# TensorE scores every expert for half the tokens of a PEER layer, and the second block runs in two pairs of tiles

**Profiler page.** How to read it: one execution, slowest core, us unless ns; L and a number is a source line. 1 busy time by engine, 2 the same in 40 slices (tenths; PEclk the granted TensorE clock), 3 DMA queues, 4 the chain that set the end, 5 groups by cost and what they waited for, 6 DMA issues and landing times. The chain is left out here.

```text
span 3016.1 us, 24315 instructions
## 1 busy us (share of the span) xinstructions
PE 2197.6 (73%) x8042; PEld 1333.1 (44%) x8042; DVE 1695.0 (56%) x3733; ACT 514.4 (17%) x1409; POOL 1269.6 (42%) x1041
## 2 busy tenths in 40 slices
PE   6997981155592594788682478979956598969988
PEld 3535861032342482433342247658423343436543
DVE  2512017968778767766577896765565854224200
ACT  1202000111210100122100452012001431004210
POOL 1000002466656666666666775664654633100000
PEclk9796996577595697899886558989978689988999
DMA  5210433698789899989889887999998879942466
GB/s 182 80 70 28 153 120 108 199 366 329 258 318 357 310 413 355 381 323 341 330 297 407 305 286 274 400 371 390 369 372 324 283 259 403 358 152 98 169 243 222
DMA packets 173485, 829.54 MB, mean 275 GB/s; under 512 B 20496, under 2 KB 21696, under 8 KB 155568
## 3 DMA queue, kind: packets, MB, share of 16 engines
q0 software_dynamic: 148464, 539.99, 48.9%
q1 hardware_dynamic: 21600, 283.19, 24.1%
q10 hardware_dynamic: 3296, 4.80, 0.5%
HBM read 825.81 MB, written 2.10 MB: 274 GB/s over the span
## 5 line engine op out<-in xcount | busy, mean ns | idle before, releaser
L326 POOL DMA_INDIRECT picks_rows<-peer_u_dram,expert x512 | 643.2, 1256 | 861.9 <-DVE expert L1545 481.2
L326 POOL DMA_INDIRECT picks_rows<-peer_v_dram,expert x512 | 618.5, 1208 | 479.5 <-DVE h L392 319.5
L386 DVE CUSTOM_DVE_ANT_0 picks_rows<-picks_rows,xn 128x1024 f32<-128x1024 f32 x512 | 611.5, 1222 | 184.5 <-DMA picks_rows<-peer_u_dram,expert 162.0
L392 DVE SCALAR_TENSOR_TENSOR h<-picks_rows,picks_weight,h 128x1024 f32<-128x1024 f32 x416 | 533.8, 1283 | 172.7 <-DMA picks_rows<-peer_v_dram,expert 98.2
L477 PE MATMUL psum<-weight_ring,hnT 128*128 128x512 f32 (+4 forms) x576 | 234.3, 568 | 15.5 <-DVE hnT L633 9.9
L1842 PE MATMUL psum<-weight_ring,aT 128*128 128x512 f32 x512 | 220.5, 593 | 2.3 <-ACT aT L2162 1.4
L415 PE MATMUL psum<-picks_rows,picks_diag 128*128 128x512 f32 x384 | 170.8, 605 | 19.1 <-ACT picks_diag L344 18.8
L477 PEld LDWEIGHTS psum<-weight_ring,hnT 128*128 128x128 f32 (+1 forms) x576 | 104.9, 184 | 143.8 <-issue 128.0
L1842 PEld LDWEIGHTS psum<-weight_ring,aT 128*128 128x128 f32 x512 | 97.0, 190 | 124.2 <-issue 121.0
L668 PE MATMUL psum<-identity_sb,n_scaled 128*128 128x128 f32 (+1 forms) x104 | 23.7, 408 | 157.1 <-DVE n_scaled L652 157.1
L477 PE MATMUL psum<-weight_ring,mergedT 128*128 128x512 f32 x256 | 115.9, 614 | 25.6 <-DVE mergedT L1267 24.2
(11 more groups left out here) (370 smaller groups left out, 2925.9 us busy)
## 6 DMA issues: line engine op xcount, KB each, us to landing
weight_ring<-slabs_dram SPq DMA_DIRECT2D x125, 2048.0 KB, 9.8
weight_ring<-slabs_dram SPq DMA_DIRECT2D x10, 1024.0 KB, 7.9
picks_rows<-peer_u_dram,expert POOLq DMA_INDIRECT x512, 7.2
picks_rows<-peer_v_dram,expert POOLq DMA_INDIRECT x512, 6.3
weight_ring<-slabs_dram SPq DMA_DIRECT2D x2, 1536.0 KB, 6.4
weight_ring<-slabs_dram SPq DMA_DIRECT2D x2, 1152.0 KB, 7.0
weight_ring<-slabs_dram SPq DMA_DIRECT2D x4, 576.0 KB, 5.9
weight_ring<-slabs_dram SPq DMA_DIRECT2D x4, 512.0 KB, 5.5
```

Source lines behind the costliest of these rows:

```text
L326: pool.indirect_dma_start(out=self.rows[:, n % GATHERS, :], out_offset=None, in_=table, in_offset=bass.IndirectOffsetOnAxis(ap=self.expert ...
L386: ins = nc.vector.tensor_tensor_reduce(out=row, in0=row, in1=self.x[t], scale=1.0, scalar=0.0, op0=ALU.mult, op1=ALU.add, accum_out=self.d ...
L392: ins = nc.vector.scalar_tensor_tensor(out=h, in0=row, scalar=self.weight[:, t % 2, k:k + 1], in1=h, op0=ALU.mult, op1=ALU.add)
```

**Old kernel.**

| what | value |
|---|---|
| measured, median of 3 runs | 3032.58 us (3027.8 to 3038.06) |
| profiled execution: its time, its span | 3017.4 us, 3016.1 us |
| TensorE busy, mean granted clock | 2197.6 us (73%), 0.821 |
| VectorE busy | 1695.0 us (56%) |
| GpSimd busy | 1269.6 us (42%) |
| moved by DMA | 829.54 MB, mean 275 GB/s |
| of it by the gathers' queue, by the weights' queue | 539.99 MB, 283.19 MB |

**Task.**

```python
    q = (x @ w_peer_q).reshape(T, PEER_HEADS, PEER_DQ)
    ...
    eidx = (e1 * PEER_NKEYS + e2).reshape(T, PEER_HEADS * PEER_TOPK)      # [512, 128] expert numbers
    gates = jax.nn.softmax(sc, axis=-1).reshape(T, PEER_HEADS * PEER_TOPK)
    ...
        act = jax.nn.gelu(jnp.einsum('td,tkd->tk', xt, peer_u[it]), approximate=False)
        return jnp.einsum('tk,tkd->td', gt * act, peer_v[it])             # peer_u, peer_v: [16384, 1024]
```

**Patch.** For tiles 2 and 3 no key rows are gathered. A new stage, `experts_stage`, takes the place of the choice stage of these tiles: TensorE multiplies the two tiles with the whole transposed key table in 32 slabs of 2 MB, ScalarE copies each 128x512 result out of PSUM and stores it to DRAM, and VectorE chooses the experts meanwhile. When all scores are stored, GpSimd gathers the picked scores, 256 indirect DMAs of one 4-byte number per partition, then the value rows of both tiles. All value rows are now added by VectorE, and TensorE adds none. The second block runs in two pairs of tiles, its shares of picks lie in the first pair's stages from the merge on, and weights come from the arrays as they are given, in rows of 2 KB, instead of packed slabs.

```diff
-SECOND = ((0, 2), (2, 3), (3, 4))
+SECOND = ((0, 2), (2, 4))
...
-BANKS = 6
-V_BANKS = (6, 7)
+BANKS = 8
...
-    "sel1": 24, "n1_1": 13, "lat_1": 13, "nq_1": 9, "nkv_1": 9, "up_1": 12, "qk_1": 16, "tq_1": 6, "tk_1": 5, "ma2_1": 26,
...
+    "ma3_1": 24, "rp_1": 31, "tr_1": 6, "re_1": 35, "rn_1": 8, "m1_1": 54, "mix_1": 15, "np_1": 14, "pq_1": 16,
+    "ex_1": 188, "m2_0": 70, "out2_0": 16, "n32_0": 4, "ff12_0": 84, "ff22_0": 78, "nf2_0": 4}
...
-def on_pe(t, k):
-
-    return t == 1 and k % 4 > 0
...
+def weight_plan(a):
+
+    def cols(w, c0, n, kt=KT, k0=0):
+        return w.rearrange("(k p) n -> p k n", p=P)[:, k0:k0 + kt, c0:c0 + n]
...
+        if first in SCORED:
+            one += [(("pu", c), a["peer_uT"][c], n) for c in range(SLABS)]
...
+    def issue_scored(self, pool, tiles, stored):
+
+
+        for signal in stored:
+            pool.wait_ge(*signal)
+        for t in tiles:
+            self.gather_scores(pool, t, range(PICKS))
+        while self.issued < self.end(tiles[-1]):
+            self.gather_row(pool)
...
+            pool.indirect_dma_start(
+                out=self.dots[:, t % 2, k:k + 1], out_offset=None, in_=self.scores[t],
+                in_offset=bass.IndirectOffsetOnAxis(ap=self.place[:, t, k:k + 1], axis=0),
+            ).then_inc(self.dots_landed[t], 16)
...
+def experts_stage(g, tag, names, tiles, xnT, pqT, room, tables, expert, place, gates):
...
+        def tensor(pe):
+            g.begin(pe)
+            for c, name in enumerate(names):
+                if c == 0:
+                    keys(pe, 0)
+                if c == next_keys and n > 1:
+                    keys(pe, 1)
+                w = g.w.view(name)
+                g.w.arrived(pe, name)
+                for j in range(n):
+                    i = n * c + j
+                    if i >= 4:
+                        pe.wait_ge(*s_copied.after(i - 3))
+                    for k in range(KT):
+                        mm = nc.tensor.matmul(bank(i), xnT[:, k, P * j:P * j + P], w[:, k, :], start=(k == 0), stop=(k == KT - 1))
+                    mm.then_inc(g.w.products_done, 1)
...
+        def scalar(act):
+            g.begin(act)
+            for c, name in enumerate(names):
+                for j, t in enumerate(tiles):
+                    i = n * c + j
+                    act.wait_ge(g.w.products_done, g.w.product(name, j))
+                    if i >= STAGES:
+
+                        act.wait_ge(*s_stored[i % STAGES].after(16 * (i // STAGES)))
+                    nc.scalar.copy(staged[:, i % STAGES, :], bank(i)).then_inc(s_copied.sem, 1)
+                    act.wait_ge(*s_copied.after(i + 1))
+                    rows = g.picks.scores[t].rearrange("(p e) o -> p (e o)", p=P)
+                    act.dma_start(rows[:, 512 * c:512 * c + 512], staged[:, i % STAGES, :]).then_inc(s_stored[i % STAGES].sem, 16)
+                g.picks.activate(act, g.picks.turns * c // SLABS)
...
+    g.picks.issue_scored(nc.gpsimd, tiles, [signal.after(0) for signal in s_stored])
```

More of the change, by code:

```diff
@@ L30 @@
 PICKS = PH * TOPK
+EXPERTS = PK * PK
+SLABS = EXPERTS // 512
 C_Q, C_KV, C_RQ, C_RK = 0, Q_LORA, Q_LORA + KV_LORA + MROPE, Q_LORA + KV_LORA + MROPE + RH * RDK
@@ L186, in linker @@
     return link
[L189 to L196, removed]
-        for b in range(2):
[L198 to L210, removed]
@@ L213, in weight_plan @@
[L213 to L233, removed]
+def weight_plan(a):
+    def cols(w, c0, n, kt=KT, k0=0):
+        return w.rearrange("(k p) n -> p k n", p=P)[:, k0:k0 + kt, c0:c0 + n]
+    plan = []
+    for run, (first, last) in enumerate(FIRST):
+        n = last - first
+        keys = n + (run == 0)
+        wide = 4 if n > 1 else 1
+        one = [("cq", cols(a["w_in"], C_Q, Q_LORA), n), ("ckv", cols(a["w_in"], C_KV, KV_LORA + MROPE), keys)]
+        one += [(("uq", b), cols(a["w_uq"], 384 * b, 384, 3), n) for b in range(2)]
+        one += [(("ukv", b), cols(a["w_ukv"], 512 * b, 512, 2), keys) for b in range(2)]
+        one += [(("rg", b), cols(a["w_in"], C_RG + 512 * b, 512), n) for b in range(2)]
+        one += [("rq", cols(a["w_in"], C_RQ, 512), n), ("rk", cols(a["w_in"], C_RK, 512), keys)]
+        one += [(("rv", b), cols(a["w_in"], C_RV + 512 * b, 512), keys) for b in range(2)]
+        for b in range(2):
+            one += [(("za", b), cols(a["w_in"], C_ZA + 512 * b, 512), wide), (("ya", b), cols(a["w_mla_out"], 512 * b, 512, 4), wide),
+                    (("zr", b), cols(a["w_in"], C_ZR + 512 * b, 512), wide), (("yr", b), cols(a["w_ret_out"], 512 * b, 512), wide)]
+        one += [(("mix", b), cols(a["w_mix_out"], 512 * b, 512), n) for b in range(2)]
+        one += [(("pq", b), cols(a["w_peer_q"], 512 * b, 512), wide) for b in range(2)]
+        if first in SCORED:
+            one += [(("pu", c), a["peer_uT"][c], n) for c in range(SLABS)]
+        plan += [((name, "first", run), view, products) for name, view, products in one]
+    for run, (first, last) in enumerate(SECOND):
+        n = last - first
+        wide = 4 if n > 1 else 1
+        two = [("u", cols(a["w_in2"], 0, 512), wide)]
+        two += [(("q", b), cols(a["w_in2"], E_Q + 512 * b, 512), n) for b in range(2)]
+        two += [("kcvc", a["w_kcvc"].rearrange("(k p) n -> p k n", p=P), wide), ("kv", cols(a["w_in2"], E_KS, 512), n),
+                ("gn", cols(a["w_in2"], E_GN, 3 * NH), n)]
+        two += [("ck1", a["w_ck1"], 1), ("cv1", a["w_cv1"], 1)]
+        for b in range(2):
+            two += [(("ga", b), cols(a["w_in2"], E_GM + 512 * b, 512), wide), (("yp", b), cols(a["w_proj_pool"], 512 * b, 512, 4), wide),
+                    (("gb", b), cols(a["w_in2"], E_GM + D + 512 * b, 512), wide), (("yn", b), cols(a["w_proj_nsa"], 512 * b, 512), wide)]
+        two += [(("out", b), cols(a["w_out"], 512 * b, 512), n) for b in range(2)]
+        two += [(("ff1", b), cols(a["w_ff1"], 512 * b, 512), wide) for b in range(D_FF // 512)]
+        two += [(("ff2", b, k), cols(a["w_ff2"], 512 * b, 512, KT, KT * k), n) for b in range(2) for k in range(4)]
+        plan += [((name, "second", run), view, products) for name, view, products in two]
@@ L278, with __init__ @@
 class Picks:
-    def __init__(self, g, ctx, peer_u, peer_v, expert, gates):
+    def __init__(self, g, ctx, peer_u, peer_v, scores, expert, place, gates):
         nc, self.g = g.nc, g
@@ L285, in __init__ @@
         sem = lambda name: nc.alloc_semaphore(name=f"picks_{name}")
-        self.expert, self.gates, self.x = expert, gates, [None] * NT
+        self.peer_u, self.peer_v, self.scores = peer_u, peer_v, scores
+        self.expert, self.place, self.gates, self.x = expert, place, gates, [None] * NT
         self.rows = sb("rows", [P, GATHERS, D])
-        self.diag = sb("diag", [P, DIAGS, P])
-        self.dots, self.active = sb("dots", [P, PICKS]), sb("active", [P, PICKS])
+        self.dots, self.active = sb("dots", [P, 2, PICKS]), sb("active", [P, PICKS])
         self.weight = sb("weight", [P, 2, PICKS])
         self.landed = [sem(f"landed{r}") for r in range(GATHERS)]
[L292 to L301, removed]
+        self.dots_landed = {t: sem(f"dots_landed{t}") for t in SCORED}
+        self.taken, self.expert_ready = sem("taken"), sem("expert_ready")
+        self.active_ready, self.weight_ready = sem("active_ready"), sem("weight_ready")
+        self.steps, self.values_at = [], []
+        for t in range(NT):
+            if t not in SCORED:
+                self.steps += [(t, "key", k) for k in range(PICKS)]
+            self.values_at.append(len(self.steps))
+            self.steps += [(t, "value", k) for k in range(PICKS)]
+        self.issued = self.used = self.activated = self.weights = self.finished = 0
         self.first = self.last = self.turn = self.turns = 0
-        self.activated = self.weights = self.finished = self.folded = 0
     def share(self, tag, turns):
@@ L309, in after, with end @@
     def after(self, turn):
-        turn = max(turn, 0)
         return self.first + (self.last - self.first) * min(turn, self.turns) // self.turns
-    def dve_done_by(self, n):
-        return self.owner[:n].count("dve")
+    def end(self, t):
+        return self.values_at[t] + PICKS
     def issue(self, pool, t):
-        self.known = 2 * PICKS * (t + 1)
         pool.wait_ge(self.expert_ready, t + 1)
[L321 to L325, removed]
-            pool.indirect_dma_start(
[L327 to L345, removed]
+        while self.issued < self.end(t):
+            self.gather_row(pool)
@@ new lines, in issue_scored, with gather_scores @@
+    def issue_scored(self, pool, tiles, stored):
[4 more added lines that the diff above has]
+        while self.issued < self.end(tiles[-1]):
+            self.gather_row(pool)
+    def gather_scores(self, pool, t, picks):
+        for k in picks:
+            if k == 0:
+                pool.wait_ge(self.expert_ready, t + 1)
+            if k == 0 and t >= 2:
+                pool.wait_ge(self.active_ready, t - 1)
```

(150 more changed lines are left out.)

133 lines of the change are left out of this document (121 added, 12 removed), and 6 rows, old and new, of the table SHARES.

**Outcome.** The edit cost 1.8% of the run time.

The changed kernel takes 3084.18 us (median; 3073.32 to 3095.2) beside 3035.32 us for the kernel before on the same chip: a ratio of 1.0181, 95% interval 1.0154 to 1.0208. The profiled executions have spans of 3085.0 us and 3016.1 us. It became slower although it moves 14% fewer bytes: 712.13 MB instead of 829.54.

A forecast was written before the change was run, and what follows sets the result against it. DMA traffic was taken to pace the kernel from 503 to about 2600 us, TensorE the last pass. First pair ending near 2455 us plus second pair's 665 gave a span near 3120, about 3130 us measured, range 3010 to 3240.

The forecast's parts named there:

- The pass ahead of it: First block's second pass: 324 instead of some 380 gathers beside it, about 675 us, ending near 1155 us instead of 1230.
- The stage's own length: New scoring stage: TensorE 442 us, traffic about 490 us at 360 GB/s, ending near 1645 us; before, near 1450.
- The score gathers: After the scoring stage: 256 on GpSimd at 0.94 + 0.30 us each, 320 us, until 1965; the merge waits.
- The first pair's end: Second block, tiles 0 and 1: value gathers and weights, 184 MB in 460 to 520 us, ending near 2455 us against 2222.
- The second pair: Second block, tiles 2 and 3: TensorE twice 319 us plus some 30 us serial, about 665 us, a gain of 130.
- The feared way to the other side: Value rows every 1.25 us, stage at 442 us: first pair ends near 2260, kernel about 2940 us; faster by over 0.3%: 0.2.
- Weights in rows of 2 KB: Weight loads: may cost some us more; given nothing in the sum.

**Why the prediction was right.**

Slower was forecast, by about 3%, at 3130 us within 3010 to 3240; 3084 us was measured, 1.8% slower.

**The main cause: the scoring stage lasts 499 us where the choice of experts had taken 214, and the 216 us by which all else is shorter do not cover the 285.** TensorE scores all 16,384 experts for 128 picks per token, 442 us at the full clock with no gap, while 64 MB of keys, 16 MB of stores and the 99 MB of picks still due keep the DMA engines 97% busy. With half of each sum left out the kernel stayed at 3091 us; with three quarters of the keys' loads left out it took 3071 us; with both left out 2975 us, and the stage 381 us. Measured against the kernel before each time, that last is 3.8%, 114 us, less than the changed kernel. How much of the stage is due to the scoring and how much to the 188 row gathers left to it, 99 of its 179 MB, no run separates.

**The pass ahead of it.** The forecast had fewer gathers beside the first block's second pass end it 75 us sooner. It ended 74 us sooner, though at 1179 us and not 1155: both ends had been put some 25 us early. The time is moved more than won: 57 row gathers fewer are issued up to there, and these 30 MB now pass in the stage, where at its 392 GB/s they would take some 76 us (an estimate). No run tests this pass alone.

**The stage's own length** was forecast at 490 us, by the traffic at 360 GB/s (179 MB at that rate are in fact 497 us), with TensorE's 442 us below it. It took 499. The traffic went faster, at 392 GB/s, and TensorE had no gap until 1623 us; of the last 55 us, VectorE spent those until 1646 on the last picks, for whose rows it waited, those until 1663 on the choice of experts, and the rest went to the second block's first norm. The forecast took traffic for the bound alone; the runs show two bounds that lie close together, so that loosening one alone wins 16 us at most.

**The score gathers** were forecast at 320 us, until 1965 us, with the merge waiting for them. They took 342 us, until 1973, and the merge did wait. They began at 1631 us, 14 us before the end forecast for the stage, and took 22 us longer, so the two errors nearly cancel. The sum puts all 320 us on the path, and only about a tenth of the 342 lies there: with the score gathers left out the kernel took 3050 us, 37 us less measured against the kernel before each time. VectorE's program takes no value row before the merge, which starts at 1917 us, and VectorE was ready for the first row at 1935 us and waited 42 us for it. That the sum came out so close is luck: the pair's stages ahead of the merge happen to take nearly as long as the score gathers beside them. With the value rows spread over the whole pair as well, the kernel took 3015 us, 31 us less again.

**The first pair's end** was forecast at 2455 us and came at 2444: 256 value rows in 471 us, 1.84 us each, with the DMA engines full at 388 GB/s. The Trainium skill, page "DMA: Bandwidth & Descriptors", section "Specifications", gives about 358 GB/s as HBM's limit per core, a stack's 716 GB/s divided by two cores. This kernel runs on one core, and the trace holds 388 GB/s through these 471 us; the measurement decides.

**The second pair** was forecast at 665 us, a gain of 130. It took 641 us, a gain of 153. This is the mis-sized term: I had doubled the 319 us that TensorE was busy in a single pass, but the pair keeps it busy for 584 us, not 638. Of these 54 us, 14 are a product that now runs once for both tiles and 12 are transposes that only single tiles need; the rest is not traced. The 24 us by which the pair is shorter than forecast and the 11 us of the first pair's end make up the difference between the 3120 us forecast as span and the 3085 measured. With the second block put back to three passes the kernel took 3172 us, so pairing itself is worth 88 us.

**The feared way to the other side**, value rows every 1.25 us and a stage of 442 us for 2940 us in all, did not come: GpSimd's 1.25 us was not the bound in the first pair, since each gather is 0.52 MB and the DMA engines passed one in 1.84 us beside the weights.

**Weights in rows of 2 KB** were given nothing, and they cost little, though no run has the changed kernel with packed slabs. Their queue's share of the engines is 24.7% of 3085 us for 282.99 MB against 24.1% of 3016 us for 283.19 MB, 5% more time (64 MB of it are keys in long runs). TensorE's waits for slabs add up to 14 us instead of 4. With the second block put back to three passes, its last pass, a single tile without gathers, took 364 us where the kernel before took 366 with packed slabs. Most slabs of the changed kernel took about 14 us from issue to landing instead of 9.8, but with three passes those of the MLP landed in 8.0 us, so that figure does not go by the length of the rows alone.

**What to carry to other kernels.**

Fewer bytes do not make a kernel faster when they vanish from stretches where another engine then sets the pace: 117 MB were saved here, and the DMA engines stood at 66 and 99 GB/s for 936 us behind the new stage. In the first 295 of these GpSimd gathered single numbers and VectorE's program took no value row; in the other 641 the last pair ran, which needs all rows gathered first. Before trading a gather for dense work, ask whether the dense work can lie beside something else; here it filled TensorE and DMA at once while the second block, which needs both, waited. And when two resources are full in one stretch, cut each alone and then both: here only cutting both showed the price.

**What the runs showed of the hardware.**

At its shortest an indirect DMA holds GpSimd equally long for 128 elements of 4 bytes and for 128 rows of 4 KB: 0.94 us, and 0.30 us to the next. The means are 1.00 us and, for value rows, 1.20 us, and single ones of either kind took up to 2.9 us. They land in 2.4 us (median) and 11.7 us. The Trainium skill, page "DMA: Bandwidth & Descriptors", section "Anatomy of one DMA — SWDGE (gpsimd) path", puts the fixed part of such a transfer at about 2.0 us; the 2.4 us of the score gathers, which hold 512 bytes, come near it.

What the row gathers got of the DMA engines went with how soon the other queue was fed: with TensorE's scoring halved the program asked for 31 key slabs within 341 us instead of 417, and 119 row gathers were issued in the first 347 us of the stage instead of 134, at a total of about 400 GB/s.
